# A diffusion backbone layer on eight cores: modulation first, feed-forward weights loaded during attention, stages in sequence

## The chip, the cores and the metric

The kernel runs on the 8 cores of one Trainium2 chip. All cores run the same program on their own data, and no core waits for another. The metric is the device time of the slowest core. Three timed runs of the kernel before gave a median of 1117.15 us (1115.68 to 1117.38).

## The reference, cut to what matters

One layer is applied to context tokens (32 requests of 256 tokens) and to latent tokens (4 requests of 1024). Each core has 1024 context tokens (four requests, "prompt" below) and 512 latent tokens of its own; it also needs keys and values of the other 512 latents of its request.

```python
shift_a, scale_a, gate_a, shift_f, scale_f, gate_f = split(silu(cond) @ w_mod + b_mod, 6)
h = rms(x, g_attn_pre) * (1 + scale_a) + shift_a
cq, ckv, kr, u, v = split(h @ w_in)              # 256, 128, 32, 512, 512 columns
u, v = gelu(u), gelu(v)
q = rms(cq, g_q) @ w_uq                          # 8 heads of 64 + 32 rotary columns
ckv = rms(ckv, g_kv)
k, val = ckv @ w_ukv                             # 8 heads: 64 key and 64 value columns
# latents: q and kr are rotated, 256 cached keys stand before the 1024 latent ones
attn = softmax(q k^T / sqrt(96)) val             # latents 1280 keys, context 256
sgu = u * (mix_128x128(layernorm(v)) + b_sgu)    # 8 channel groups of 64
x = x + gate_a * rms([attn, sgu] @ w_o, g_attn_post)
h = rms(x, g_ffn_pre) * (1 + scale_f) + shift_f
x = x + gate_f * rms(relu(h @ w_ff1)**2 @ w_ff2, g_ffn_post)
```

The model width is 1024, the hidden width of the feed-forward part 4096. Each condition (context, and the latent request's own) has its six modulation vectors. Outputs are x of both kinds, and ckv and kr of the context tokens. Inputs and outputs are f32; the matmul operands are bf16.

## The kernel before, in words

Every operation goes through a small recorder: KB.op, KB.group and KB.dma (L86 to L119) give each one semaphore waits for the last writer of what it reads and the last users of what it writes. Each engine runs its instructions in the order in which the program writes them; the order of the code is thus the order of every queue. All operations are issued from helper lines, so the profile shows TensorE's matmuls at L207 and transposes at L210, ScalarE's activations at L190, and VectorE's operations at L193 (two tensors), L198 or L197 (scalars), L201 (scalar and tensor) and L204 (copies). Loads that turn f32 into bf16 are issued from GpSimd (POOL), all others from SyncE (SP).

**First modulation** (emit_mod L318, called L405 to L423). w_mod comes in 12 chunks of 512 columns; chunks 0 to 5 make shift, scale and gate of the attention part. Two buffers hold chunks. For each condition eight matmuls take the conditioning column, copied out to 128 columns (srep), as weights, so that every partition holds the same row. VectorE adds the bias, and for shift and scale takes the diagonal out by four products with an identity and a sum. Between the chunks stand the operations of the rotary tables (rope_gen L339) and the loads of w_in, w_uq, w_ukv, w_sgu and w_o. A barrier ends the stage (L442).

**Fronts** (front_A L475, front_B L484). A front takes 512 tokens in four tiles of 128: load, sum of squares on ScalarE (Square), root, scaling on VectorE; then transposes, projection by w_in, norms of cq and ckv, gelus of u and v, layernorm of v. The rotary key has projections of its own, twice eight matmuls of 512 columns with padded weights. The other half's front makes keys only, the own half's is full. All token tiles stay in SBUF (x1, 12 tiles), and their loads go out well before they are used.

**Attention** (L615). V is built by build_V, K by build_K head by head (L599). A step of the latent attention takes one tile of 128 keys and 512 queries:

```python
act(pt[:, 0:nq], psf(b)[:, 0:nq], AF.Exp, ["ps%d" % b], [ptn], scale=ATTN_SCALE)
kb.group("pe", [mm(psf(pacc)[:, 0:nq], lw_of(h, kt), pt[:, 0:nq], kt == 0, kt == nkt - 1),
                mm(psf(pden)[:, 0:nq], ones_bf[:, :], pt[:, 0:nq], kt == 0, kt == nkt - 1)],
```

The second product, with ones, gives the sums of the softmax; normalise (L618) takes the reciprocal on VectorE (L626) and multiplies. Prompt attention has 256 queries and 256 keys a request, and one exp for both key tiles.

**Gating and output** (sgu_and_out L703). Mixer products and bias products for all groups, a product with u, the projection by w_o, post norm, gate and residual.

**Order in the middle.** Latent fronts, latent attention, front_A of prompt group 0, sgu_and_out of the latents; then for each of two prompt groups front_B, V, two attentions, front_A of the next group, sgu_and_out (L744 to L760).

**Second modulation and weights** (L762 to L815). A barrier, then chunks 6 to 11 through one buffer (emit_mod2 L787), with the loads of w_ff1 and w_ff2 between them (wgroup_dma L783), then a barrier.

**Feed-forward** (ff1 L852, ff2 L862, tail L870). Six groups of 256 tokens, 32 steps each: eight matmuls of 256 columns, Relu, square, four matmuls of 512 columns. At step 10 of a group the next one's statistics are made (prep_stats L828), at steps 14 to 21 its transposes.

## Time and profile before

| quantity | value |
|---|---|
| timed runs, median | 1117.15 us |
| profiled execution, span of the slowest core | 1119.7 us |
| span of the eight cores in it | 1090.8 to 1119.7 us |
| TensorE busy (matmuls) | 744.6 us, 67% |
| TensorE weight loads (beside the matmuls) | 409.8 us, 37% |
| VectorE busy | 435.2 us, 39% |
| ScalarE busy | 345.3 us, 31% |
| GpSimd busy | 81.6 us, 7% |
| DMA | 58.05 MB in 38608 packets, mean 52 GB/s |

The span runs from the first to the last recorded instruction of the slowest core in one profiled execution; the durations below come from it, and its span stands 2.5 us above the median of the timed runs. A busy share is a mean over stages that differ, so the stages are read one by one, by windows of the trace. "Granted clock" (PEclk) is the share of TensorE's full speed that it had in a window. A group of instructions is written as output<-inputs with the program's names; after a bar stand busy time and the mean of one in ns, after the second bar the idle time ahead of them on their engine, with what ended it.

### The profile page before, as it was taken

To read this page: it belongs to the slowest core of one execution; us is meant where nothing else is said; L and a number is where in the kernel's file an instruction comes from. 1 tells how busy PE (TensorE), PEld (TensorE's weight loads), DVE (VectorE), ACT (ScalarE), POOL (GpSimd) and SP (SyncE) were. 2 spreads that over 40 slices of the span, in tenths; PEclk is the share of its full clock that TensorE was granted. 3 is DMA by queue.
4 is the path that set the end of the run, shared out by engine and by line. 5 is a ranking of instruction groups with operands and counts; after the bars stand their busy time and mean duration, and the time that the engine had idled before them with its cause. 6 is when DMAs were issued, how large, how long until landed. Compare 5 with 4: busy or idle time off the path is not lost.

```text
span 1119.7 us, 14484 instructions; the slowest of 8 cores (1090.8 to 1119.7 us)
## 1 busy us (share of the span) xinstructions
PE 744.6 (67%) x4097; PEld 409.8 (37%) x4097; DVE 435.2 (39%) x775; ACT 345.3 (31%) x815; POOL 81.6 (7%) x131
## 2 busy tenths in 40 slices
PE   2224158577767766667671242249999999999995
PEld 1001044122233333332340010027666665656663
DVE  2447231645654157531762123013242424242423
ACT  0000244444534454335421000024243433324322
POOL 3002000011101100010102001200000000000000
PEclk9566568779988865869576556559999999999998
DMA  8997700000000200000003999994000100000000
GB/s 140 167 141 110 230 14 1 0 1 1 1 1 1 88 1 1 1 13 1 1 1 60 162 156 144 151 164 84 2 39 1 39 1 39 2 38 2 31 8 39
DMA packets 38608, 58.05 MB, mean 52 GB/s; under 512 B 4322, under 2 KB 26244, under 8 KB 38532
## 3 DMA queue, kind: packets, MB, share of 16 engines
q0 software_dynamic: 29104, 35.41, 22.1%
q1 hardware_dynamic: 9428, 21.72, 6.9%
q8 instruction: 37, 0.61, 0.2%
q14 instruction: 39, 0.32, 0.1%
HBM read 85.58 MB, written 6.95 MB: 83 GB/s over the span
## 4 chain that ended last, share of the span: by engine, by line
PE 53%; DMA 17%; DVE 11%; ACT 9%; issue 7%; POOL 0%; ACTq 0%; DVEq 0%; SPq 0%; POOLq 0%
PE psb L207 51%; DMA wm<-w_mod 16%; ACT junk L190 3%; ACT PT L190 2%; DVE rec L626 2%; PE psb L210 2%; DVE hT L193 2%; DMA x<-xs 1%; ACT stat L190 1%; DVE xq L197 1%; DVE vn L193 1%; ACT L190 1%; DVE h2T L193 1%; DVE KTh L204 1%; ACT hT L190 1%
## 5 line engine op out<-in xcount | busy, mean ns | idle before, releaser
L207 PE MATMUL psb<-w_bf,hid 128*128 128x512 bf16 x768 | 198.8, 382 | 11.2 <-DVE xn L193 6.3
L207 PE MATMUL psb<-h2T,w_bf 128*128 128x256 bf16 x1536 | 201.8, 276 | 0.9 <-ACT h2T L190 0.9
L207 PE MATMUL psb<-wm,srep 128*128 128x512 bf16 x192 | 70.5, 549 | 171.1 <-DMA wm<-w_mod 164.6
L207 PEld LDWEIGHTS psb<-h2T,w_bf 128*128 128x128 bf16 x1536 | 151.8, 99 | 60.6 <-issue 2.2
L193 DVE TENSOR_TENSOR hid<-rl 128x256 bf16<-128x256 f32 x192 | 80.7, 425 | 222.1 <-PE psb L207 135.1
L190 ACT ACTIVATE rl<-psb 128x256 f32<-128x256 f32 x192 | 73.1, 384 | 223.0 <-PE psb L207 175.2
L207 PEld LDWEIGHTS psb<-wm,srep 128*128 128x128 bf16 x192 | 24.5, 132 | 216.6 <-issue 212.5
L207 PEld LDWEIGHTS psb<-w_bf,hid 128*128 128x128 bf16 x768 | 73.2, 98 | 64.1 <-issue 15.9
L190 ACT ACTIVATE PT<-psb 128x512 bf16<-128x512 f32 x112 | 65.4, 596 | 57.7 <-PE psb L207 54.7
L207 PE MATMUL psb<-PT,Vt 128*128 128x512 bf16 (+1 forms) x144 | 57.3, 398 | 28.2 <-ACT PT L190 13.7
L193 DVE TENSOR_TENSOR mrow<-psb,bm 128x512 f32<-128x512 f32 x24 | 16.6, 691 | 144.4 <-PE psb L207 143.4
L626 DVE RECIPROCAL rec<-psb 64x256 f32<-64x256 f32 (+1 forms) x24 | 54.8, 2284 | 18.8 <-PE psb L207 18.4
L190 ACT ACTIVATE junk<-psb 128x512 bf16<-128x512 f32 (+2 forms) x76 | 37.5, 494 | 69.6 <-PE psb L207 66.7
L207 PE MATMUL psb<-PT,ones_bf 128*128 128x512 bf16 (+1 forms) x144 | 58.3, 405 | 0.0
L190 ACT ACTIVATE xn<-x 128x1024 bf16<-128x1024 f32 x12 | 12.6, 1053 | 147.0 <-DVE G_f L193 146.4
L207 PE MATMUL psb<-w_in_bf,hT 128*128 128x416 bf16 (+2 forms) x224 | 49.5, 392 | 3.2 <-DVE hT L198 3.2
L207 PE MATMUL psb<-xq,KTh 96*128 96x512 bf16 (+1 forms) x144 | 50.0, 408 | 0.0
L207 PE MATMUL psb<-w_o_bf,hT 128*128 128x512 bf16 x192 | 43.7, 387 | 6.7 <-DVE hT L193 5.6
L190 ACT ACT_TABLE_LOAD x10 | 12.8, 1283 | 105.1 <-DVE tmpa L193 49.3
L207 PEld LDWEIGHTS psb<-PT,Vt 128*128 128x128 bf16 x144 | 16.4, 114 | 72.1 <-issue 68.0
L204 POOL COPY KTh<-krT 32x256 bf16<-32x256 bf16 (+1 forms) x40 | 21.8, 564 | 203.7 <-DVE KTh L204 115.0
L204 DVE CAST KTh<-psb 64x512 bf16<-64x512 f32 (+1 forms) x32 | 19.7, 616 | 39.6 <-PE psb L207 38.0
(158 smaller groups left out, 819.8 us busy)
## 6 DMA issues: line engine op xcount, KB each, us to landing
w_bf<-w_ff POOLq DMA_DIRECT2D x16, 1024.0 KB, 28.9
wm<-w_mod POOLq DMA_DIRECT2D x12, 1024.0 KB, 16.1
x<-xs SPq DMA_DIRECT2D x8, 512.0 KB, 13.1
x<-xp SPq DMA_DIRECT2D x8, 512.0 KB, 5.0
yp<-x SPq DMA_DIRECT2D x8, 512.0 KB, 2.6
bm<-b_mod SPq DMA_DIRECT2D x12, 256.0 KB, 9.0
w_in_bf<-w_in POOLq DMA_DIRECT2D x1, 2880.0 KB, 51.5
w_o_bf<-w_o POOLq DMA_DIRECT2D x1, 2048.0 KB, 26.2
```

Source lines behind the costliest of these rows:

```text
L190: return kb.op("act", lambda e: e.activation(out=out, in_=in_, func=func, **kw), reads, writes)
L193: return kb.op(eng, lambda e: e.tensor_tensor(out=out, in0=in0, in1=in1, op=op), reads, writes)
L197: return kb.op(eng, lambda e: e.tensor_scalar(out=out, in0=in0, scalar1=s1, scalar2=None, op0=op0), reads, writes)
L204: return kb.op(eng, lambda e: e.tensor_copy(out, in_), reads, writes)
L207: return lambda e: e.matmul(out, lhsT, rhs, start=start, stop=stop)
L210: return lambda e: e.transpose(out, in_, ident)
L626: kb.op("dve", lambda e: e.reciprocal(out=rec[po:po + 64, 0:nq], in_=den), reads=["ps%d" % pden], writes=["rec%d" % (h % 2)])
```

## The change

**Weights** come from the host in the order in which they are stored in SBUF, so that a partition reads one long row: w_mod as 12 chunks, w_in in two parts, w_ff1 and w_ff2 together as 32 tiles wf of 2048 columns. All SBUF addresses are given by hand.

**Modulation.** The chunk buffers are three. A chunk does both conditions in eight matmuls of 32 weight columns, four column groups side by side in the output rows; a copy and four small f32 products with a selection matrix sum them into columns. Gate rows for all partitions are made from columns by an f32 product with ones (gate_rows). Chunks 0 to 3 come before the fronts of the latents, chunks 4 to 11 between these and the latent attention.

**Fronts** use two token buffers xf: tile t+2 is loaded after tile t is scaled. The rotary key is rotated on VectorE, with tokens in partitions; its own projections are gone. The layernorm's roots stand after each pair of gelus.

**Attention.** V tiles hold columns of ones between the heads of a pair, and one product gives both values and sums. K is built for a head pair at a time. One exp takes 1024 columns over two PSUM banks. The reciprocal is Ln and Exp on ScalarE.

**Output.** Mixers write 64 rows each; the bias comes in by a VectorE operation; the norm and gate go in place in PSUM on 1024 columns; the new x is written to DRAM (x1d) and read again by the feed-forward part through five buffers (load_xr).

**Feed-forward weights** are loaded by POOL into places that come free: tiles 0 to 5 at the end of modulation, 6 to 9 after the latent output, 10 to 19 after the second prompt front, 20 to 31 after the second prompt attention.

**Order.** Each stage ends in the code before the next one begins; only the first two token loads of the next front go out ahead.

```diff
-                    fns.append(mm(psf(pden)[:, 0:nq], ones_bf[:, :], pt[:, kt * nq:(kt + 1) * nq], kt == 0, kt == nkt - 1))
...
-    front_A(xs[512:1024, :], [4, 5, 6, 7])
-    front_B([4, 5, 6, 7], 1, False, 768, 512, None)
-    front_A(xs[0:512, :], [0, 1, 2, 3])
-    front_B([0, 1, 2, 3], 1, True, 256, 0, None)
-    build_V(list(range(10)), lambda kt: kt * 128)
-    attention(0, 512, 0, 1280, 0, 0)
-    front_A(xp[0:512, :], [4, 5, 6, 7])
-    sgu_and_out([0, 1, 2, 3], 1, None)
     for g in range(2):
-        slots = [4 + 4 * g + t for t in range(4)]
-        front_B(slots, 0, True, 0, None, g * 512)
-        build_V([0, 1, 2, 3], lambda kt: kt * 128)
-        for j in range(2):
-            attention(j * 256, 256, j * 256, 256, 2 * j, j * 256)
         if g == 0:
-            front_A(xp[512:1024, :], [8, 9, 10, 11])
-        sgu_and_out(slots, 0, None)
...
-    mod2_dma(6)
-    wgroup_dma(0)
-    for j in range(6, 12):
-        emit_mod2(j)
-        if j + 1 < 12:
-            mod2_dma(j + 1)
-        wgroup_dma(j - 5)
-    wgroup_dma(7)
...
+    spots = [r0 + 4096 * i for i in range(6)] + [e1 + 4096 * i for i in range(4)] + [e2 + 4096 * i for i in range(10)] \
+        + [e3 + 4096 * i for i in range(4)] + [e4 + 4096 * i for i in range(8)]
...
+    wf = [at("wf%d" % i, [128, 2048], BF16, spots[i]) for i in range(32)]
+    def wf_dma(i, *old):
+        kb.dma("pool", wf[i][:], w_ff[i], "wf.%d" % i, True, writes=kb.names(*old) if old else [])
...
+    def mod_dma(j):
+        kb.dma("pool", wm[j % 3][:], w_mod[j], "wm%d" % (j % 3), True)
...
+    def emit_mod(j, bank):
+        w = wm[j % 3]
+        fns = [mm(psf(bank)[32 * (kc % 4):32 * (kc % 4) + 32, :], sTp[:, kc, :], w[:, kc, :], kc < 4, kc >= 4) for kc in range(8)]
+        kb.group("pe", fns, reads=["sTp", "wm%d" % (j % 3)], writes=["ps%d" % bank])
+        r = mr[j % 2]
+        cp("dve", r[:], psf(bank), ["ps%d" % bank], ["mr%d" % (j % 2)])
+        kb.group("pe", [mm(psf(bank)[:, 2 * a:2 * a + 2], r[:, a * 128:(a + 1) * 128], sel[:], True, True) for a in range(4)],
+                 reads=["mr%d" % (j % 2), "sel"], writes=["ps%d" % bank])
+        tt("dve", mcol[:, 4 * j:4 * j + 4, :], psf(bank)[:, 0:8].rearrange("p (a c) -> p a c", c=2),
+           cv[:, CB + 4 * j:CB + 4 * j + 4].unsqueeze(2).to_broadcast([128, 4, 2]), ALU.add, ["ps%d" % bank, "cv"], ["mcol.%d" % (j // 2)])
...
+    def gate_rows(dst, dname, which, c, bank, dg, dgname):
+        for half in range(2):
+            tt("dve", dg, ident_f[:].unsqueeze(1).to_broadcast([128, 4, 128]),
+               gcol[:, which, c, 4 * half:4 * half + 4].unsqueeze(2).to_broadcast([128, 4, 128]), ALU.mult,
+               ["ident_f", "gcol%d" % which], [dgname])
+            kb.group("pe", [mm(psf(bank), ones_f[:], dg.rearrange("p a b -> p (a b)"), True, True)], reads=["ones_f", dgname], writes=["ps%d" % bank])
+            cp("act", dst[:, half * 512:half * 512 + 512], psf(bank), ["ps%d" % bank], [dname])
...
+    def front(src, c, full, sb, ks, kcol, rsel, out_row0, banks):
+        rot = itertools.cycle(banks)
+        XN = ["xn%d.%d" % (sb, t) for t in range(4)]
+        own = ["uT%d" % sb] + ["vn%d.%d" % (sb, t) for t in range(4)]
+        for t in range(4):
+            xt, xr = xf[t % 2], "xf%d" % (t % 2)
+            act(xn[sb][:, t, :], xt[:], AF.Square, [xr], [XN[t], "fs%d" % t] + own, accum_out=stat[:, t:t + 1])
+            rstd_from(stat[:, 4 + t:5 + t], stat[:, t:t + 1], 1.0 / D, ["fs%d" % t], ["fr%d" % t])
+            ts("dve", xn[sb][:, t, :], xt[:], stat[:, 4 + t:5 + t], None, ALU.mult, None, [xr, "fr%d" % t, XN[t]], [XN[t]])
+            if t + 2 < 4:
+                load_xf(src, t + 2)
...
+            tt("dve", w[0], k4[:, :, :, 0], cs_, ALU.mult, krn + ["rtok"], ["rw0"])
+            tt("dve", w[1], k4[:, :, :, 1], sn_, ALU.mult, krn + ["rtok"], ["rw1"])
+            tt("dve", o4[:, :, :, 0], w[0], w[1], ALU.subtract, ["rw0", "rw1"], tms)
...
+            act(g, psf(b), AF.Gelu_apprx_tanh, ["ps%d" % b], [gn])
+            kb.op("dve", lambda e, g=g, t=t: e.bn_stats(out=stat[:, 160 + 6 * t:166 + 6 * t], in_=g), reads=[gn], writes=["bn%d" % t])
+            kb.op("dve", lambda e, t=t: e.bn_aggr(out=stat[:, 184 + 2 * t:186 + 2 * t], in_=stat[:, 160 + 6 * t:166 + 6 * t]), reads=["bn%d" % t], writes=["mv%d" % t])
+            if t % 2 == 1:
+                v2 = stat[:, 184 + 2 * (t - 1):184 + 2 * (t + 1)].rearrange("p (t two) -> p t two", two=2)[:, :, 1]
+                rstd_from(stat[:, 192 + t - 1:192 + t + 1], v2, 1.0, ["mv%d" % (t - 1), "mv%d" % t], ["vr%d" % (t // 2)])
...
+    def lw_of(h, k):
+        o = (h // 2) * 192 + (h % 2) * 64
+        return vt(k)[:, o:o + 128]
...
+    def build_K(hp, ks, k0, n, slots, bank):
+        kb.group("pe", [mm(psf(bank)[:, 0:n], w_ukv_bf[:, 0, 2 * hp:2 * hp + 2, :], ckvT[ks][:, k0:k0 + n], True, True)],
+                 reads=["w_ukv"] + ["ck%d.%d" % (ks, i) for i in range(k0 // 256, (k0 + n + 255) // 256)], writes=["ps%d" % bank])
+        for e in range(2):
+            buf, c0 = slots[e]
+            cp("dve", KT[buf][0:64, c0:c0 + n], psf(bank)[64 * e:64 * e + 64, 0:n], ["ps%d" % bank], ["KT%d.n" % buf])
...
+        no, do = 64 * e, 64 * (1 - e)
+        r = rec[(h // 2) % 2]
+        rn = "rec%d.%d" % ((h // 2) % 2, e)
+        act(r[no:no + 64, :], psf(acc)[do:do + 64, :], AF.Ln, ["ps%d" % acc], [rn])
+        act(r[no:no + 64, :], r[no:no + 64, :], AF.Exp, [rn], [rn], scale=-1.0)
+        tt("dve", cat[no:no + 64, h // 2, :], psf(acc)[no:no + 64, :], r[no:no + 64, :], ALU.mult, ["ps%d" % acc, rn], ["cat.%d" % (h // 2)])
...
+            act(PT[s % 3][:], psq[w][:], AF.Exp, wn, ["PT%d" % (s % 3)], scale=ATTN_SCALE)
+            pv(s)
+            h = of_head(s)
+            if h is not None:
+                normalise(h)
...
+    def out_stage(sb, src, row0, banks):
...
+        for k in range(4):
+            b = next(rot)
...
+                   for j in range(4) for e in range(2)]
+            kb.group("pe", fns, reads=["vn%d.%d" % (sb, t) for t in range(4)] + ["wsguT"], writes=["ps%d" % b])
+            m3 = psf(b).rearrange("p (j q) -> p j q", j=4)
+            stt("dve", m3, m3, cv[:, CGS + k:CGS + k + 1], biasT[:, k, :].unsqueeze(1).to_broadcast([128, 4, 128]),
+                ALU.mult, ALU.add, ["ps%d" % b, "cv", "biasT"], ["ps%d" % b])
+            tt("dve", cat[:, 4 + k, :], psf(b), uT[sb][:, k, :], ALU.mult, ["ps%d" % b, "uT%d" % sb], ["cat.%d" % (4 + k)])
+            yield
...
         for t in range(4):
+            w = 1 + t % 2 if len(banks) > 2 else 0
...
+            ti_ = row0 // 128 + t
+            s = ti_ % 3
             for half in range(2):
+                kb.group("pe", [mm(psq[w][:, half * 512:half * 512 + 512], cat[:, kc, t * 128:(t + 1) * 128], w_o_bf[:, kc, half * 512:half * 512 + 512], kc == 0, kc == 7)
+                                for kc in range(8)], reads=cr + ["w_o"], writes=[wn[half]])
+            act(junk[:], psq[w][:], AF.Square, wn, ["junk", "os%d" % (t % 2)], accum_out=stat[:, 200 + t:201 + t])
+            rstd_from(stat[:, 204 + t:205 + t], stat[:, 200 + t:201 + t], 1.0 / D, ["os%d" % (t % 2)], ["or%d" % (t % 2)])
+            stt("dve", psq[w][:], psq[w][:], stat[:, 204 + t:205 + t], Gt[:], ALU.mult, ALU.mult, wn + ["or%d" % (t % 2), "Gt"], wn)
+            tt("dve", xo[s][:], xo[s][:], psq[w][:], ALU.add, ["xo%d" % s] + wn, ["xo%d" % s])
+            kb.dma("sp", x1d[row0 + t * 128:row0 + (t + 1) * 128, :], xo[s][:], "xo%d" % s, False, writes=["x1d.%d" % ti_])
+            if t + 3 < 4:
+                load_xo(src, row0, t + 3)
...
+    emit_mod(0, 0)
+    mod_dma(3)
+    kb.dma("pool", w_inB_bf[:], w_inB, "w_inB", True)
+    kb.dma("pool", w_uq_bf[:].rearrange("p c h d -> p c (h d)"), w_uq, "w_uq", True)
+    kb.dma("pool", w_uq_prt[:], w_uqp, "w_uq_prt", True)
+    kb.dma("pool", w_ukv_bf[:].rearrange("p a h d -> p (a h d)"), w_ukv, "w_ukv", True)
+    kb.dma("pool", wsguT[:], w_sgu, "wsguT", True)
+    emit_mod(1, 1)
+    rope_tables()
+    emit_mod(2, 0)
+    mod_dma(4)
+    mod_dma(5)
+    emit_mod(3, 1)
+    mod_done(0)
+    kb.dma("pool", w_o_bf[:], w_o, "w_o", True)
+    mod_dma(6)
+    run(front(xoth, 1, False, 1, 0, 768, 1, None, ALLB))
...
+    load_xf(xown, 0)
+    load_xf(xown, 1)
+    run(front(xown, 1, True, 0, 0, 256, 0, None, ALLB))
...
+    emit_mod(4, 0)
+    emit_mod(5, 1)
+    mod_dma(7)
+    mod_dma(8)
+    gate_col(0)
...
+    gate_rows(Gt, "Gt", 0, 1, 0, dg, "rec0.0")
+    for j in range(6, 12):
+        emit_mod(j, j % 2)
+        if j + 3 < 12:
+            mod_dma(j + 3)
+    mod_done(1)
+    gate_col(1)
...
+    kb.barrier(exclude=("wf.", "w_o"))
+    for i in range(6):
+        wf_dma(i, "wm")
+    for t in range(3):
+        load_xo(xown, 0, t)
+    load_xf(xp[0:512, :], 0)
+    load_xf(xp[0:512, :], 1)
+    run(attn_sample())
+    run(out_stage(0, xown, 0, ALLB))
+    gate_rows(Gt, "Gt", 0, 0, 0, dg, "rec0.0")
+    for i in range(6, 10):
+        wf_dma(i, "CT", "ST", "w_uq_prt", "w_uq_swp", "Vt.4", "Vt.5", "Vt.6", "Vt.7", "Vt.8", "Vt.9")
...
     for g in range(2):
+        src = xp[g * 512:(g + 1) * 512, :]
+        sb = (g + 1) % 2
+        run(front(src, 0, True, sb, 1, 0, None, g * 512, ALLB))
+        for t in range(3):
+            load_xo(src, 512 + g * 512, t)
         if g == 0:
+            load_xf(xp[512:1024, :], 0)
+            load_xf(xp[512:1024, :], 1)
+        else:
+            for i in range(10, 20):
+                wf_dma(i, *e2n)
+        run(attn_prompt(sb, 1))
+        if g == 1:
+            for i in range(20, 24):
+                wf_dma(i, *e3n)
+            for i in range(24, 32):
+                wf_dma(i, *e4n)
+        run(out_stage(sb, src, 512 + g * 512, ALLB))
...
+    xr = [at("xr%d" % i, [128, D], F32, e6 + 4096 * i) for i in range(5)]
+    kb.barrier(exclude=("wf.",))
+    for c in (1, 0):
+        gate_rows(G_f[c], "G_f%d" % c, 1, c, 0, dgf[:], "dgf")
...
+        kb.dma("sp", xr[n % 5][:], x1d[n * 128:(n + 1) * 128, :], "xr%d" % (n % 5), True, reads=["x1d.%d" % n])
+    for n in range(4):
+        load_xr(n)
...
+        for n in (2 * sg + 4, 2 * sg + 5):
+            if n < 12:
+                load_xr(n)
...
```

## Rows read from the trace of the kernel before

**Rows 1.** --windows of the eight stages: start:end, length, busy (x count) by engine, PEclk, DMA, GB/s

```profile
0.00:136.30 136.30, 36.98 (x111) 13.72 (x111) 58.34 (x123) 12.86 (x18) 21.44 (x41) 0.68 0.90 152
136.30:198.75 62.45, 43.85 (x241) 25.79 (x242) 16.71 (x32) 28.82 (x77) 2.33 (x8) 0.77 0.08 28
198.75:232.40 33.65, 18.30 (x49) 5.03 (x48) 23.15 (x37) 10.91 (x22) 1.25 (x1) 0.66 0.00 1
232.40:318.20 85.80, 68.55 (x259) 20.67 (x258) 46.86 (x46) 47.51 (x81) 8.73 (x7) 0.95 0.00 1
318.20:349.00 30.80, 21.68 (x130) 12.39 (x130) 19.26 (x25) 10.39 (x30) 2.53 (x2) 0.83 0.00 1
349.00:593.70 244.70, 170.85 (x817) 87.37 (x815) 117.39 (x187) 103.44 (x250) 24.32 (x48) 0.72 0.04 12
593.70:752.15 158.45, 39.56 (x113) 13.78 (x113) 31.62 (x72) 8.06 (x18) 20.96 (x24) 0.59 0.98 143
752.15:1119.70 367.55, 344.85 (x2384) 231.10 (x2384) 121.82 (x256) 123.32 (x322) 0.00 (x0) 0.97 0.09 27
```

**Rows 2.** the page's chain that ended last, by line, as shares of the span

```profile
PE psb L207 51%; DMA wm<-w_mod 16%; ACT junk L190 3%; ACT PT L190 2%; DVE rec L626 2%; PE psb L210 2%; DVE hT L193 2%; DMA x<-xs 1%; ACT stat L190 1%; DVE xq L197 1%; DVE vn L193 1%; ACT L190 1%; DVE h2T L193 1%; DVE KTh L204 1%; ACT hT L190 1%
```

**Rows 3.** --windows of three stretches with loads, columns as in rows 1

```profile
126.00:130.00 4.00, 0.37 (x2) 0.14 (x2) 0.29 (x1) 1.62 (x3) 0.00 (x0) 0.50 1.00 359
600.00:735.00 135.00, 31.75 (x83) 10.93 (x84) 24.22 (x60) 0.00 (x0) 18.44 (x22) 0.58 1.01 148
752.00:764.00 12.00, 11.85 (x81) 8.57 (x82) 3.23 (x8) 3.07 (x8) 0.00 (x0) 0.84 1.18 210
```

**Rows 4.** --timeline of TensorE at the start: start us, us, operation, count

```profile
11.57 0.50 PEld L207 LDWEIGHTS psb<-ident_f,rows 18*128 18x128 f32 x2 [11.57 <-issue]
37.12 6.25 PE L207 MATMUL psb<-wm,srep 128*128 128x512 bf16 x16 [11.09 <-DMA wm<-w_mod]
```

**Rows 5.** the page's DMA issues: count, KB each, median us to landing

```profile
x<-xs SPq DMA_DIRECT2D x8, 512.0 KB, 13.1
x<-xp SPq DMA_DIRECT2D x8, 512.0 KB, 5.0
```

**Rows 6.** --lines --by-form of ScalarE: count | busy us, mean ns | idle before

```profile
L190 ACT ACTIVATE PT<-psb 128x512 bf16<-128x512 f32 x112 | 65.4, 596 | 57.7 <-PE psb L207 54.7
L190 ACT ACTIVATE xn<-x 128x1024 bf16<-128x1024 f32 x12 | 12.6, 1053 | 147.0 <-DVE G_f L193 146.4
L190 ACT ACTIVATE rec<-rec 64x256 f32<-64x256 f32 x16 | 6.6, 412 | 1.7 <-ACT rec L190 0.4
L190 ACT ACT_TABLE_LOAD x10 | 12.8, 1283 | 105.1 <-DVE tmpa L193 49.3 <-DVE kf L204 26.3 <-PE psb L207 20.1
```

**Rows 7.** --lines --by-form of VectorE

```profile
L626 DVE RECIPROCAL rec<-psb 64x512 f32<-64x512 f32 x8 | 26.8, 3351 | 8.1 <-PE psb L207 8.0
L204 DVE CAST KTh<-psb 64x512 bf16<-64x512 f32 x24 | 16.4, 683 | 38.8 <-PE psb L207 38.0
L201 DVE SCALAR_TENSOR_TENSOR gv<-psb,stat,G_a 128x512 f32<-128x512 f32 x24 | 18.0, 748 | 10.1 <-ACT stat L190 10.1
```

**Rows 8.** --timeline of ScalarE, one pair of key tiles in latent attention

```profile
248.38 1.30 ACT L190 ACTIVATE PT<-psb 128x512 bf16<-128x512 f32 x2 [0.40 <-PE psb L207]
```

**Rows 9.** --lines --by-form of TensorE, the products with ones

```profile
L207 PE MATMUL psb<-PT,ones_bf 128*128 128x512 bf16 x80 | 31.6, 395 | 0.0
```

**Rows 10.** --timeline of TensorE, end of the latent output projection and behind it

```profile
345.54 3.61 PE L207 MATMUL psb<-w_o_bf,hT 128*128 128x512 bf16 x16 [0.37 <-DVE gv L201]
348.99 0.61 PE L210 MATMUL psb<-ident_bf,xq 128*128 128x128 bf16 x8
```

**Rows 11.** --timeline of VectorE and ScalarE in feed-forward, first tail, next statistics

```profile
820.92 1.60 DVE L201 SCALAR_TENSOR_TENSOR x<-h2T,stat,x 128x512 f32<-128x512 f32 x2
827.57 1.05 ACT L190 ACTIVATE xn<-x 128x1024 bf16<-128x1024 f32 x1
```

1058 lines of the change are left out of this document (472 added, 586 removed).

## Prediction

> **What bounds the kernel now.** I read the busy time by stage first, then the chain of waits, then the DMA rates. By stage [rows 1] the span of 1119.7 us has eight parts: 136.3 us to the first transposes, 62.45 for the two latent fronts, 33.65 in which q, V and the first K are built, 85.8 of latent attention, 30.8 of gating and output projection, 244.7 for the two prompt groups, 158.45 in which the second modulation is made and the feed-forward weights come in, 367.55 of feed-forward. The reader is to see three regimes. In parts one and seven the DMA share is 0.90 and 0.98 and TensorE is busy a quarter of the time: they are bound by loads. In the last one TensorE is busy 344.85 of 367.55 us at a granted clock of 0.97: it is bound by matmuls. Between them the DMA stands nearly still (share 0.00 to 0.08) and the engines wait for one another. The chain of waits puts 16% of the span on the loads of w_mod alone [rows 2]. So the large gain is to load the feed-forward weights while the DMA is idle; the question is what the rest gives back.
>
> **Part by part.** Each stage gets its time after.
>
> *Start to first transposes, 136.3 now.* The broadcast loads of bias, gate and layernorm vectors go (by their shapes 2.6 MB at the start alone), and the other half's front starts as soon as modulation chunk 3 is in. In front of it on the POOL queue stand three chunks of 1.05 MB and the first 0.85 MB of the input projection; with it 5.05 MB written as bf16. At 148 GB/s, the rate of the long load stage [rows 3], that is 34 us; 1.4 MB of f32 on SP at 359 GB/s [rows 3] adds 4, the start 3: chunk 3 lands at 41. A chunk on TensorE is now eight matmuls of 512 columns for both conditions at once; sixteen took 6.25 us [rows 4], so 3.1; then a copy (0.7) and four small f32 products, whose eight weight loads take 0.25 us each [rows 4], 2.0; with the waits 6.5. The rope tables, some thirty VectorE operations of at most 512 columns between chunks 1 and 2 (14 us), end at about 40, before chunk 3. At 48 VectorE is free to scale the first token tile, and only that releases the load of tile 2, since there are two x buffers instead of four slots. Such a load takes 5.0 us, and 13.1 where others queue beside it [rows 5]; here they do, for the last two tiles I take 7. Square (1.05 us [rows 6]), root and scaling follow: transposes at 61. Bounds 52 (loads twice as quick) and 72 (13 us a tile).
>
> *The two fronts, 62.45 now.* Gone are the separate k-rope products, 32 matmuls of 512 columns (7 to 12 us by the clock; 9). New on the path: six small rope operations on VectorE in each front (3), the late tiles 2 and 3 of the own half with Square, root and scaling (11; today all four lie ready), and two more switches of activation tables a front, since the roots of the gating layernorm now stand between the gelus, 1.28 us each [rows 6], mostly beside matmuls (1.5). 62.45 - 9 + 3 + 11 + 1.5 = 69, between 60 and 80. The Trainium skill (ScalarE: Activation LUTs, What ACT_TABLE_LOAD costs) speaks against this edit: a switch to another set costs a drain on top of the load, about 2.66 us together. By that the six added switches of all fronts would cost 16 us of ScalarE instead of 7.7, and the sum would be some 4 us higher; the row has the load alone.
>
> *The other eight chunks, new here.* They follow the own front, at 130. Chunks 4 to 6 are in by then; chunk 7 is only asked for when chunk 4 has been used, and the gate rows stand in front of chunk 6. With three buffers a chunk costs the larger of its load (1.05 MB at 148: 7.1 us) and its 6.5 us on TensorE. Five loads, the tail of the last, the memsets of V and the barrier: 183, so 53. Bounds 40 and 60. The Trainium skill (TensorE: Matmul & The Clock Gate, Part 3: Packing small matmuls) says that products of 32 weight columns in different column groups run side by side; the eight would then take about 0.9 us, only the loads would count, and the sum would be some 8 us lower. No row of before has such a product; rival (b) has the case.
>
> *q, V, K, 33.65 now.* q-rope is done for four heads at once: 2 x (2 + 4) VectorE operations of 512 columns instead of 24; V is ten copies on two engines, K of the first pair six copies at 0.68 [rows 7]. VectorE: 2.8 for q, 8.3 rope, 3.5 V, 2 for the shared rope rows, 3.6 K: 20 (16 to 26).
>
> *Latent attention, 85.8 now.* A pair of key tiles takes 1.70 us: two exps, 1.30, and a wait of 0.40 for TensorE [rows 8]; 80 products with ones make 31.6 us of TensorE [rows 9]. These go, because columns of ones inside V give the sum in the same product. Reciprocals (3.35 us [rows 7]) become Ln and Exp on ScalarE. TensorE's part of a pair falls from six matmuls to four, 1.35 to 0.90 us by 16 in 3.61 [rows 10], so ScalarE decides: one exp over 1024 columns. The trace has 0.596 for 512 and 1.05 for 1024 from SBUF [rows 6]; I take 1.13 with the gap, 40 times, 45. Ln and Exp on 64x512: 0.41 for 256 columns [rows 6], so 0.65 each, 8 heads, 10.5. TensorE would be busy 60% and may drop to its low level now and then: 6 more. 62 in all; bounds 52 (exps at 1.06, no gaps) and 73 (1.2 GHz throughout: 2048 columns, 1.71 a step).
>
> *Gating and output, 30.8 now.* 32 mixer products instead of 128, but two VectorE operations a group, 1.44 together: 6 us before the projection can start. It takes 14 us, and twice 1.5 for a pair of banks (ScalarE 2.1 and VectorE 2.85 a tile, by 0.748 for a half [rows 7]). 23.5 (20 to 27).
>
> *The prompt groups, 244.7 now.* Today the next group's tokens are normalised before the output projection: the transposes follow the last projection without a gap [rows 10]. In sequence that is gone. Behind the last projection come ScalarE's root and VectorE's two operations (5 us); in group 0 the gate rows, twice a build, a product and a copy (6); then Square, scaling, the loads of tiles 2 and 3 (4), their Square and scaling: TensorE idle for 22 us in group 0, 14 in group 1. From transposes on: 5 for these, 7.5 for the first projection, 5.5 to the transposed queries, 15.5 for gate and value columns, 12 to the first score (VectorE copies), 20 for eight heads on ScalarE at 2.5 each, 6 and 16.5 for gating and output, partly side by side: 90 with a little slack. 22 + 90 + 14 + 90 = 216; bounds 195 (gaps of 10, 88 each) and 240.
>
> *The stage between, 158.45 now.* What is left: the last tile's operations 5, its write to DRAM 3, the barrier, four gate half-rows at 2.6 (10.5), statistics and transposes as today, 10. 28.5; the f32 products of 512 columns have no row: bounded by 0.4 (one pass) and 1.7 us (four passes at the low level) each, the stage by 22 and 36. The weights: tiles 10 to 31, 11.5 MB, are released from the second prompt front on, at about 437; at 148 GB/s they are in by 515, and feed-forward wants tile n at 528 + 1.75n. Hidden, with 65 us to spare for the last.
>
> *Feed-forward, 367.55 now.* The same matmuls. The tokens come back from DRAM: two loads go out behind the tail's last operation (820.92 [rows 11]) and its output write, and the Squares want them at 827.57 and a little over 1 us later [rows 11]. A load of 5.0 us [rows 5] just fits. 367.5, up to 380 if each of four groups waits 3 us.
>
> Sum: 61 + 69 + 53 + 20 + 62 + 23.5 + 216 + 28.5 + 367.5 = 900.5. The timed runs have their median at 1117.15 beside the profiled span of 1119.7, 2.5 lower: **898 us**.
>
> On the loads: they now read 16 KB in a row instead of 2. 148 GB/s were written while all cores loaded; at 752 to 764, the end of the loads, 210 [rows 3]. At 180 the first stage gains 7 us and the eight chunks 5; below 148 nothing in the change pushes them.
>
> **Rivals.** (a) *The sequence costs more than I count*: each change of stage leaves TensorE at its low level, and its products then set the pace. For it: the middle parts run at 0.66 to 0.83 already [rows 1]. Against it: there ScalarE and VectorE decide. Latent attention 73, prompt groups 240, fronts 80: 945. (b) *Chunks overlap, loads run at 180*: first stage 52, eight chunks 40, latent attention 55: 870; with prompt gaps of 10, 853. For it: 210 GB/s in one row; against: only where loading ends. (c) *The background load isn't one*: POOL's queue is in order, and a tile that waits for the last reader of its place holds all behind it. If none went out before the barrier (499), 16.8 MB would take 113 us, the last tile would land at 612 and is wanted at 582: 30 us more, 928. Against it: POOL has little else to do, and the first six places are free before attention. (d) *Slower*: feed-forward runs at 1.2 instead of 2.4 GHz. Its 192 steps of 4096 columns take 328 us at the high level and 328 more at the low one: 1226. It decides where over two thirds of the part run low, which eats the 219 us gained. For it: the part starts behind an idle stretch. Against it: so it does today, and has 0.97 [rows 1].
>
> **How the numbers follow.** Forecast 0.70, (a) 0.11, (b) 0.13, (c) 0.04, (d) 0.02. The bounds of the stages add up to 76 us below and 94 above; half of them, since they won't all fall on one side, gives 860 to 945, and (b) takes the lower end to 852: a range of 852 to 945. 0.2% is about what a measurement can tell from no change. Faster 0.97, since only (d) reaches 1117 at all; within 0.2% 0.01; slower 0.02.
>
> **What would show it.** First transposes near 61 us, first score near 203; no wait of TensorE for w_mod after 183; exps of 1024 columns at 1.05 to 1.15 us; TensorE idle some 22 and 14 us ahead of the prompt groups' transposes; feed-forward beginning near 530 and lasting 367 without a wait for wf. It would be wrong if feed-forward waits for weights or for xr, if TensorE and not ScalarE sets the attention step, or if modulation ends before 165 or after 195.

## The result, and where the time went

The changed kernel takes 993.32 us (median of four runs, 991.86 to 995.38) where the kernel before takes 1117.27 beside it: a ratio of 0.8896 with a 95% interval of 0.8879 to 0.8912. It is faster, as forecast, but by 124 us and not by 219. The profiled execution has a span of 991.0 us on its slowest core; the forecast for that was 900.5. Its eight cores span 972.0 to 991.0 us, and each trace below is of the slowest core of one execution: a difference of a few us between the spans of two traces says little, the same stretch compared in both says more. All times are medians of fast runs: two executions, one of the kernel with one root for the layernorm (1012.66 us) and one of the kernel before (1154.21 us), ran with a lower granted clock on one die and are left out.

The first view is the same as in [rows 1], the busy time by stage, with the stages of the forecast (start:end and length; busy time and count of TensorE, its weight loads, VectorE, ScalarE and GpSimd; granted clock, DMA share, GB/s).

```profile
0.00:68.26 68.26, 11.54 (x64) 7.83 (x65) 19.05 (x50) 12.55 (x24) 12.53 (x33) 1.00 0.95 167
68.26:153.24 84.98, 39.70 (x229) 24.78 (x230) 26.95 (x80) 31.97 (x80) 0.00 (x0) 0.71 0.41 82
153.24:201.51 48.27, 26.94 (x132) 16.50 (x133) 12.64 (x28) 1.19 (x2) 6.59 (x6) 0.50 0.65 110
201.51:227.12 25.61, 11.62 (x30) 3.11 (x31) 19.37 (x31) 5.34 (x9) 2.12 (x4) 0.63 0.67 164
227.12:289.88 62.76, 46.37 (x170) 15.25 (x170) 15.80 (x26) 48.12 (x54) 1.06 (x2) 0.90 0.15 26
289.88:315.64 25.76, 16.79 (x97) 7.43 (x96) 12.55 (x15) 6.16 (x14) 2.12 (x4) 0.87 0.58 102
315.64:577.93 262.29, 142.20 (x660) 69.61 (x660) 99.51 (x169) 107.56 (x214) 6.34 (x12) 0.69 0.28 71
577.93:622.18 44.25, 11.00 (x25) 3.20 (x25) 8.00 (x9) 10.76 (x22) 3.70 (x7) 0.54 0.76 173
622.18:991.00 368.82, 346.53 (x2384) 231.50 (x2384) 121.86 (x256) 123.22 (x322) 1.58 (x3) 0.97 0.11 35
```

| stage | before, us | forecast, us | measured, us | off by |
|---|---|---|---|---|
| start to first transposes | 136.3 | 61 | 68.3 | +7 |
| two latent fronts | 62.5 | 69 | 85.0 | +16 |
| other eight chunks | (in stage seven) | 53 | 48.3 | -5 |
| q, V, K | 33.7 | 20 | 25.6 | +6 |
| latent attention | 85.8 | 62 | 62.8 | +1 |
| gating and output | 30.8 | 23.5 | 25.8 | +2 |
| two prompt groups | 244.7 | 216 | 262.3 | +46 |
| stage between | 158.5 | 28.5 | 44.3 | +16 |
| feed-forward | 367.6 | 367.5 | 368.8 | +1 |

The prompt groups became longer than before the change, and three stages, the latent fronts, the prompt groups and the stage between, hold 78 of the 90 us that are missing. The largest term came as forecast: feed-forward runs at 0.97 of the clock and waits for no weight tile (waits of TensorE from 620 us to the end, us in total, times, longest):

```profile
PE psq L200 <- DVE xn L184: 6.3, 5, 1.3
PE psq L200 <- DVE stat L917: 5.4, 5, 1.3
PE psq L200 <- ACT h2T L181: 0.9, 1, 0.9
PE psq L203 <- ACT h2T L181: 0.4, 1, 0.4
```

ScalarE's forms (count, busy us, mean ns, idle before) show the exps at 1.02 us for 1024 columns, where the forecast took 1.13 with the gap and expected to see 1.05 to 1.15, and 16 table loads where the kernel before has 10:

```profile
L181 ACT ACTIVATE PT<-psq 128x1024 bf16<-128x1024 f32 x56 | 56.0, 1022 | 30.5 <-PE psq L200 30.0
...
L181 ACT ACT_TABLE_LOAD x16 | 20.5, 1283 | 64.4 <-DVE kf L197 22.6 <-PE psq L200 20.8 <-DVE stat L543 8.2
```

The loads at the start run at 183 GB/s; rival (b) took 180, the forecast the 148 of [rows 3].

```profile
13.00:46.00 33.00, 8.79 (x52) 6.02 (x56) 12.53 (x39) 7.76 (x14) 4.80 (x9) 1.00 1.01 183
```

Where the 46 us of the prompt groups lie is seen in TensorE's timeline of group 0 (start us, us, operation, count, idle before it and what ended that): 32.3 us from the transposes to the end of the value products at 373.1, then 21.8 to the first scores, 30.9 to the mixers, 26.0 to the end of the output projection, 15.7 to the next transposes. The forecast had 33.5, 12, 20, 22.5 and 14 for these five parts. In group 1 the second part takes 21.7 and the third 30.5, so the two groups lose 19.5 us up to the first scores and 21.4 us in the heads.

```profile
340.82 3.57 PE L203 MATMUL psq<-ident_bf,xn 128*128 128x128 bf16 x32 [13.22 <-DVE xn L188]
...
366.02 7.07 PE L200 MATMUL psq<-w_inB_bf,hT 128*128 128x512 bf16 x32
...
381.99 5.55 PE L200 MATMUL psq<-cqnT,w_uq_bf 128*96 128x512 bf16 x12 [8.03 <-DVE qT L197]
...
394.88 1.91 PE L200 MATMUL psq<-qT,KT 96*128 96x256 bf16 x8
...
425.82 1.92 PE L200 MATMUL psq<-wsguT,vn 128*64 128x128 bf16 x32
...
467.54 3.57 PE L203 MATMUL psq<-ident_bf,xn 128*128 128x128 bf16 x32 [15.73 <-DVE xn L188]
```

### The profile page after: what moved, and what is told of

Same layout as the page of the kernel before. It is cut to its first block, busy times and chain, and to the rows that moved or that the text cites. A ratio compares the mean times of both kernels' runs of the same rounds, so it can differ in the third digit from the quotient of the medians.

```text
span 991.0 us, 13144 instructions; the slowest of 8 cores (972.0 to 991.0 us)
## 1 busy us (share of the span) xinstructions
PE 652.7 (66%) x3786; PEld 379.2 (38%) x3786; DVE 335.7 (34%) x660; ACT 346.9 (35%) x741; POOL 36.0 (4%) x71
## 3 DMA queue, kind: packets, MB, share of 16 engines
q1 hardware_dynamic: 12256, 34.60, 10.1%
## 4 chain that ended last, share of the span: by engine, by line
PE 54%; DMA 15%; ACT 11%; DVE 11%; issue 7%; DVEq 0%; ACTq 0%; SPq 0%; POOLq 0%
PE psq L200 52%; DMA wm<-w_mod 6%; DMA xf<-xs 5%; ACT PT L181 3%; DMA x1d<-xo 3%; PE psq L203 2%; ACT rec L181 2%; DVE KT L197 2%; ACT junk L181 2%; ACT stat L181 1%; DVE psq L192 1%; ACT xn L181 1%; DMA xf<-xp 1%; DVE h2T L184 1%; DMA xo<-xp 1%
## 5 line engine op out<-in xcount | busy, mean ns | idle before, releaser
L200 PE MATMUL psq<-wf,hid 128*128 128x512 bf16 x768 | 199.4, 382 | 11.7 <-DVE xn L184 6.3
L200 PE MATMUL psq<-h2T,wf 128*128 128x256 bf16 x1536 | 202.7, 277 | 1.0 <-ACT h2T L181 0.9
L200 PEld LDWEIGHTS psq<-h2T,wf 128*128 128x128 bf16 x1536 | 152.1, 99 | 61.8 <-issue 3.8
L181 ACT ACTIVATE rl<-psq 128x256 f32<-128x256 f32 x192 | 72.9, 383 | 224.7 <-PE psq L200 176.6
L200 PEld LDWEIGHTS psq<-wf,hid 128*128 128x128 bf16 x768 | 73.3, 98 | 64.9 <-issue 16.7
L203 PE MATMUL psq<-ident_bf,xn 128*128 128x128 bf16 x224 | 28.1, 276 | 80.6 <-DVE xn L188 79.0
L181 ACT ACTIVATE PT<-psq 128x1024 bf16<-128x1024 f32 x56 | 56.0, 1022 | 30.5 <-PE psq L200 30.0
L200 PE MATMUL psq<-w_o_bf,cat 128*128 128x512 bf16 x192 | 48.0, 414 | 25.0 <-DVE cat L184 20.7
L181 ACT ACTIVATE junk<-psq 128x256 bf16<-128x256 f32 (+3 forms) x64 | 35.5, 555 | 78.2 <-PE psq L200 75.1
L203 PEld LDWEIGHTS psq<-ident_bf,xn 128*128 128x128 bf16 x224 | 22.3, 126 | 86.7 <-issue 85.8
L200 PE MATMUL psq<-qT,KT 96*128 96x512 bf16 (+1 forms) x144 | 43.3, 420 | 1.6 <-DVE KT L197 1.6
L200 PEld LDWEIGHTS psq<-sel,mr 128*128 128x128 f32 x96 | 21.4, 328 | 34.4 <-issue 34.4
## 6 DMA issues: line engine op xcount, KB each, us to landing
xf<-xs SPq DMA_DIRECT2D x8, 512.0 KB, 15.1
```

Of the source, the lines that this page charges most:

```text
L181: return kb.op("act", lambda e: e.activation(out=out, in_=in_, func=func, **kw), reads, writes)
L200: return lambda e: e.matmul(out, lhsT, rhs, start=start, stop=stop)
L203: return lambda e: e.transpose(out, in_, ident)
```

## The experiments

Every kernel below is the changed kernel with the edit shown; its time is a median, and the ratio stands against the kernel before on the same chip. "Off" is against the 993.3 us of the changed kernel.

**Ln one head later.** 965.54 us, ratio 0.8641 (0.8619 to 0.8662): 28 us off.

```diff
-        yield from steps(8, score, pv, lambda h: h)
+        yield from steps(8, score, pv, lambda h: h - 1 if h else None)
+        normalise(7)
```

> The changed kernel with one edit: in prompt attention the Ln, Exp and product of head h are issued one head later, behind the exp of head h+1. In the changed kernel a head takes 3.83 us there, and ScalarE stands idle 1.47 us of it in front of Ln, which waits for the product with V. Theory A (order): ScalarE's queue puts the next exp behind a Ln that waits for TensorE; with Ln one head later the wait goes and a head takes ScalarE's own 2.35 us (1.02 + 0.59 + 0.63 and gaps), so 8 heads save 11 to 12 us a group, 22 in all: 993 to about 971. Theory B (clock): TensorE at its low level sets the pace of a head, with some 2 us of products and the semaphores between; then a head stays above 3.4 us and the time is 986 or more.

Theory A holds. ScalarE in the changed kernel, one head of prompt attention: behind the exp it waits 1.47 us for the product with V, since Ln of the same head is next in its queue.

```profile
402.45 0.59 ACT L181 ACTIVATE rec<-psq 64x512 f32<-64x512 f32 x1 [1.47 <-PE psq L200]
...
403.78 1.02 ACT L181 ACTIVATE PT<-psq 128x1024 bf16<-128x1024 f32 x1
406.27 0.59 ACT L181 ACTIVATE rec<-psq 64x512 f32<-64x512 f32 x1 [1.47 <-PE psq L200]
```

And with the edit, in ScalarE's and TensorE's timelines: no wait, a head in 2.38 us instead of 3.82.

```profile
399.87 0.59 ACT L181 ACTIVATE rec<-psq 64x512 f32<-64x512 f32 x1
...
401.20 1.02 ACT L181 ACTIVATE PT<-psq 128x1024 bf16<-128x1024 f32 x1
402.25 0.59 ACT L181 ACTIVATE rec<-psq 64x512 f32<-64x512 f32 x1
...
404.97 0.60 PE L200 MATMUL psq<-PT,VtA 128*128 128x256 bf16 x4 [1.35 <-ACT PT L181]
...
407.35 1.01 PE L200 MATMUL psq<-PT,VtA 128*128 128x256 bf16 x4 [1.35 <-ACT PT L181]
```

First scores to mixers is 19.3 us there in both groups (393.73 to 413.07 in group 0), against 30.9 and 30.5, and 20 in the forecast. That is 22.8 of the 28 us; the rest lies in no single stretch. Theory B is out: the granted clock of the stretch was 0.50 in both groups, and rose to 0.68 and 0.59 by the change of order alone. A head takes 2.38 us whether the four products with V run at the higher level (0.60 us) or at the lower one (1.01 us), so the clock did not set the pace.

**Weights behind the token tiles.** 975.32 us, 0.8742 (0.8717 to 0.8767): 18 us off.

```diff
-    mod_dma(4)
-    mod_dma(5)
...
-    kb.dma("pool", w_o_bf[:], w_o, "w_o", True)
-    mod_dma(6)
...
+    f = front(xown, 1, True, 0, 0, 256, 0, None, ALLB)
+    for _ in range(4):
+        next(f)                     # the own front's four tiles
+    mod_dma(4, ["fr3"])             # waits for the fourth tile's sum
+    mod_dma(5)
+    mod_dma(6)
+    kb.dma("pool", w_o_bf[:], w_o, "w_o", True)
+    run(f)
```

> The changed kernel with one edit: modulation chunks 4 to 6 and w_o are asked for only when the fourth token tile of the own latent front has been summed on ScalarE; nothing else moves. In the changed kernel the loads of token tiles take 11 to 16 us beside these weights, and TensorE stands idle 18.5 and 25.9 us ahead of the transposes of the two fronts. Theory A (place): the weights take the DMA engines from the tiles without need, since the DMA stands nearly idle from 105 to 153 us; tiles then land in 5 to 7 us, the first transposes stand at 60 to 64 us instead of 68, the own ones at 85 to 92 instead of 108, and the time falls by 14 to 22 us to 971 to 979. Theory B (volume): the bytes have to come in anyway before the chunks can be used; chunk 4 then starts no earlier than 150 us and the time stays within 4 us of 993.

Theory A holds for the own front. TensorE's transposes of the two latent fronts in the changed kernel, then with the edit:

```profile
68.26 3.57 PE L203 MATMUL psq<-ident_bf,xn 128*128 128x128 bf16 x32 [18.46 <-DVE xn L188]
...
108.09 3.57 PE L203 MATMUL psq<-ident_bf,xn 128*128 128x128 bf16 x32 [25.85 <-DVE xn L188]
```

```profile
67.84 3.57 PE L203 MATMUL psq<-ident_bf,xn 128*128 128x128 bf16 x32 [18.39 <-DVE xn L188]
...
92.61 3.57 PE L203 MATMUL psq<-ident_bf,xn 128*128 128x128 bf16 x32 [10.66 <-DVE xn L188]
```

The first ones did not move (67.8; 60 to 64 was expected), because the second part of w_in and the small weights still stood in front of the tiles; in the kernel with five edits below, which holds these too, they stand at 58.7. A token tile takes 7.5 us to land in the median, where it took 15.1. The first use of chunk 4 came at 136.95 instead of 153.24, and from chunk 4 to chunk 11 it is 39.4 us as before: the bytes that were held back come in while the changed kernel has the DMA engines idle (DMA share 0.00 from 105 to 153 us).

**Fourth residual tile early.** 985.82 us, 0.8829 (0.8793 to 0.8865): 7.5 us off.

```diff
+            kb.dma("sp", xf[0][:], src[384:512, :], "xf0", True)   # group 1, ahead of its attention
...
-            if t + 3 < 4:
+            if t + 3 < 4 and row0 != 1024:
                 load_xo(src, row0, t + 3)
```

> The changed kernel with one edit: the fourth residual tile of prompt group 1 is loaded early into a token buffer that is free by then, instead of behind the first x1d write on SP's queue. In the changed kernel that load goes out at 578.8 us, the writes of tiles 1 and 2 stand behind it, the last addition waits 5.5 us for it, and the last write lands at 598.4; feed-forward's first product is at 622.2. Theory A (queue): SP's in-order queue makes the chain; without the load the last addition ends near 582.5 and the time falls by 5 to 8 us, to 985 to 988. Theory B (engines): the background loads hold the DMA engines, so the writes land no earlier; the time stays within 2 us of 993.

Theory A holds. In the changed kernel's stage between, SP and VectorE read:

```profile
570.79 0.33 SPq L119 DMA_DIRECT2D x1d<-xo  x1
...
572.82 1.22 DVE L184 TENSOR_TENSOR xo<-xo,psq 128x1024 f32<-128x1024 f32 x1
...
578.82 0.33 SPq L119 DMA_DIRECT2D xo<-xp  x1
...
579.24 9.17 SPq L119 DMA_DIRECT2D x1d<-xo  x3
...
579.98 1.29 DVE L192 SCALAR_TENSOR_TENSOR psq<-psq,stat,Gt 128x1024 f32<-128x1024 f32 x1 [0.84 <-ACT stat L181]
586.80 1.22 DVE L184 TENSOR_TENSOR xo<-xo,psq 128x1024 f32<-128x1024 f32 x1 [5.53 <-DMA xo<-xp]
...
598.40 2.58 SPq L119 DMA_DIRECT2D xr<-x1d  x4
```

The first write of a new x goes out at 570.8. The load of the fourth residual tile is next in SP's queue, and waits until that write has left its buffer, at 578.8. The second tile was ready at 574.0, but its write stands behind the load; the last addition, ready at 581, waits for the load until 586.8; the barrier waits for the last write until 598.4. With the edit the last addition starts at 580.9 instead of 586.8, and its write lands at 588.4: 6.3 us behind the addition's end, where it took 10.4.

**No background load.** 1014.31 us, 0.9089 (0.9049 to 0.9129): 21 us more.

```diff
-    for i in range(6):              # and the other early loads of wf likewise
-        wf_dma(i, "wm")
...
     kb.barrier(exclude=("wf.",))
+    for i in range(32):
+        wf_dma(i)
```

> The changed kernel with no background load: all 32 feed-forward weight tiles are asked for behind the last barrier, which ends at 598 us in the changed kernel. Theory A (loads outrun use for a while): at the 183 GB/s of the start a tile takes 2.9 us and at the 148 GB/s of the kernel before 3.5; the tile n is wanted at 622 + 1.75n, so the last one is 18 to 36 us late and the time is 1011 to 1029, less what earlier stages gain without loads beside them (up to 8). The kernel before's 158 us stage was then long because nothing ran beside its loads, not for want of a background. Theory B (the background carries the gain): the whole 16.8 MB stand on the path, some 95 to 113 us, and the time is above 1070.

Theory A holds. Feed-forward's first product stood at 607.9, 14 us earlier than in the changed kernel (up to 8 were expected), and TensorE then waited 25 times for a weight tile (waits of TensorE):

```profile
PE psq L200 <- DMA wf<-w_ff: 28.3, 25, 2.0
```

The stage between, in the same kernel, has the same order in SP's queue, but no addition and no later write waits for the load in it: the first write leaves its buffer in 2.7 us, and the last one lands 3.0 us after the addition (SP's and VectorE's instructions).

```profile
569.30 0.33 SPq L119 DMA_DIRECT2D x1d<-xo  x1
...
571.96 0.33 SPq L119 DMA_DIRECT2D xo<-xp  x1
...
579.88 1.22 DVE L184 TENSOR_TENSOR xo<-xo,psq 128x1024 f32<-128x1024 f32 x1
...
584.13 3.02 SPq L119 DMA_DIRECT2D xr<-x1d  x4
```

Without the background feed-forward takes 405.9 us, 37 more, and what stands ahead of it 14 us less: the background is worth 21 us of the 158 that the stage between had before. What the rest of that gain is due to was not taken apart. In this kernel and the changed one the second modulation no longer stands in this stage, between the weights; here the loads also run beside feed-forward's first steps.

**q, V and K among the projections.** First spread over gate and value products: 988.65 us, 0.8856 (0.8819 to 0.8893), 5 us off.

```diff
-        run(front(src, 0, True, sb, 1, 0, None, g * 512, ALLB))
...
+        f = front(src, 0, True, sb, 1, 0, None, g * 512, ALLB)
+        for _ in range(18):         # up to the transposed queries
+            next(f)
+        run(build_prompt(sb, 1), f) # one piece of each in turn
```

> The changed kernel with one edit: in the prompt groups the products and copies for q, V and K stand between the gate and value projections instead of behind them, and half of K's copies go to ScalarE. In the changed kernel 22 us pass from the last value product to the first score in each group. Theory A (place): these are copies of two engines that could run beside the 15 us of projection; the stretch falls to 6 to 9 us, the first exp waits for the layernorm's roots only, and the two groups save 26 to 30 us: about 965. Theory B (load): VectorE and ScalarE are full during the projections (gelus, statistics, table loads), so that the copies delay these as much as they gain: less than 8 us in all, 985 or more.

Theory B's number came, but the trace shows an order and no full engine. VectorE's copies of K stand behind the layernorm's scaling, which waits 2.1 us for ScalarE's root; ScalarE's copies wait 3.6 us for VectorE's, since both write the same KT; TensorE waits 5.1 us for them, and the last value products with it (timelines of the three engines):

```profile
383.04 1.20 DVE L189 TENSOR_SCALAR vn<-gv,stat 128x512 bf16<-128x512 f32 x2 [2.07 <-ACT stat L181]
...
385.73 1.28 DVE L197 CAST KT<-psq 64x512 bf16<-64x512 f32 x2
...
386.51 1.19 ACT L196 ACTIVATE KT<-psq 64x512 bf16<-64x512 f32 x2 [3.57 <-DVE KT L197]
...
387.25 1.18 PE L200 MATMUL psq<-ckvT,w_ukv_bf 128*128 128x512 bf16 x2 [5.11 <-ACT KT L196]
```

Then between the gate products alone (the edit against the one above): 979.14 us, 0.8766 (0.8736 to 0.8796), 14 us off.

```diff
-        run(build_prompt(sb, 1), f)
+        bp = build_prompt(sb, 1)
+        for _ in range(4):          # two pieces, then one gate product
+            next(bp)
+            next(bp)
+            next(f)
+        run(f)
```

> The changed kernel with q, V and K of the prompt groups built between the four gate products alone, before any value product; half of K's copies on ScalarE. (Spread over gate and value products they saved 5 us in all: the copies of K stood on ScalarE behind the layernorm's root, and the value products behind them.) Theory A (order on ScalarE): with the copies ahead of the layernorm's roots nothing waits twice; the first exp stands right behind the last root, some 8 to 12 us earlier in each group, and the time is 970 to 978. Theory B (load): VectorE and ScalarE are full in these 30 us whatever the order, and the time is 984 or more.

The time falls between the two theories, nearer to A, but the trace gives A less than that. ScalarE now begins its first exp right behind the last root:

```profile
388.07 0.20 ACT L181 ACTIVATE stat<-stat 128x2 f32<-128x2 f32 x1
388.18 1.01 ACT L181 ACTIVATE PT<-psq 128x1024 bf16<-128x1024 f32 x1
```

Yet it begins 51.6 us behind the transposes of group 0 instead of 55.2, so 3.6 us earlier and not 8 to 12: the layernorm's own chain (gelus, statistics, table loads, roots) ends later than the copies and is what the exp now waits for. From the transposes to the mixers the trace has 80.4 us instead of 85.0 in group 0, and 81.2 instead of 84.2 in group 1; that accounts for 7.6 of the 14 us. The profiled run also reached its first prompt transposes 4 us sooner, in stages that the edit does not touch.

**The sequence undone.** 973.12 us, 0.8719 (0.8692 to 0.8746): 20 us off.

```diff
+    def weave(o, f):
+        for p in "ofofooofofo":     # parts of the output stage, tiles of the next front
+            next(o if p == "o" else f)
+        run(o)
...
-    run(out_stage(0, xown, 0, ALLB))
-    gate_rows(Gt, "Gt", 0, 0, 0, dg, "rec0.0")
+    weave(out_stage(0, xown, 0, ALLB), f)
...
```

> The changed kernel with one edit: the sequence is undone at two places. The four token tiles of the next prompt front are normalised between the parts of the output stage ahead of it (two behind the first mixers, two behind the first projections), and the context gate rows are made behind the front of prompt group 0 instead of ahead of it. In the changed kernel TensorE stands idle (but for the gate rows' products) from 315.6 to 340.8 us and from 451.8 to 467.5. Theory A (the sequence is what costs): both gaps fall to 2 to 4 us, 35 us less, of which up to 6 come back as longer output stages: 960 to 968. Theory B (given back): on VectorE and ScalarE the normalising stands in front of the output stage's own operations, whose chain grows by as much; at most 12 us are saved, 981 or more.

Between the theories. The gaps of 25.2 and 15.7 us went (the first transposes stand at 315.8), but half of the gain was given back. The transposed tiles are copied by VectorE, behind the output stage's own operations (a wait of 4.57 us on TensorE's timeline), and from the transposes to the projection it takes 9.5 and 7.8 us instead of 4.5. The gate rows, now behind the layernorm, lengthen the stretch from the value products to the first scores of group 0 from 21.8 to 27.5 us. The two output stages grow by 1.3 and 3.7 us.

```profile
322.46 1.86 PE L203 MATMUL psq<-ident_bf,xn 128*128 128x128 bf16 x16 [4.57 <-DVE xo L184]
```

**Last weight tiles held.** 987.90 us, 0.8849 (0.8831 to 0.8868): 5.4 us off.

```diff
-            for i in range(24, 32):
-                wf_dma(i, *e4n)
...
     kb.barrier(exclude=("wf.",))
+    for i in range(24, 32):
+        wf_dma(i)
```

> The changed kernel with one edit: feed-forward weight tiles 24 to 31 are asked for behind the last barrier instead of beside the last output stage. In the changed kernel the write of a token tile takes 8 to 10 us there beside these loads, and the feed-forward outputs, written alone, 2.6. Theory A (the background is not free: its loads lengthen the writes and the residual load that the path waits for): the first write lands in 3 to 5 us, the fourth residual tile and the last write come earlier by 8 us or more, 983 to 986. Theory B (the path there is SP's order and the fixed time of a round trip): within 2 us of 993. Either way the held tiles land by 630 and are wanted from 664 on, so nothing is lost.

In part theory A, with a time between the two: the last write now lands 6.1 us after the addition instead of 10.4. The residual load in front of it took about as long as before (6.3 us of wait, 5.5 before), since the tiles before the 24th still ran.

**One root for the layernorm.** 987.6 us, 0.8839 (0.8801 to 0.8877): 6 us off.

```diff
-            if t % 2 == 1:
-                rstd_from(stat[:, 192 + t - 1:192 + t + 1], v2, ...)
+            if t == 3:
+                rstd_from(stat[:, 192:196], v4, ...)
```

> The changed kernel with one edit: the four gelus of the value columns stand together (two of their tiles in the buffers of the reciprocals), with one root behind them, so a full front has two activation table loads fewer. Theory A (the loads lie beside matmuls but for the last pair): the chain from the last value product to the queries' copies is shorter by 1 to 1.5 us in each of the three full fronts, 3 to 5 us in all: 988 to 990. Theory B (each switch costs 2.66 us of the path, as the Trainium skill's page ScalarE: Activation LUTs says of a load with its drain): 3 x 2 x 2.66 = 16 us, 977.

Theory A; 977 lies below the interval. In group 0 the stretch from the first value product to the first score is 26.85 us instead of 28.86; in the three full fronts 2.0, 1.8 and 2.1 us are saved, 5.9 in all. That is less than the two loads by themselves (2.57 us), though the edit also takes out one root. The Trainium skill (ScalarE: Activation LUTs, What ACT_TABLE_LOAD costs) counts 2.66 us a switch, load and drain together. That much does not show here: in the kernel with q, V and K spread, ScalarE ends a copy at 387.70 us, loads a table and begins the next gelu at 389.01, 1.3 us later. The measurement decides.

**The stage between without its round trip.** 970.43 us, 0.8696 (0.8680 to 0.8712): 23 us off, 15 more than the residual tile alone.

```diff
-    kb.barrier(exclude=("wf.",))
-    for c in (1, 0):
-        gate_rows(G_f[c], "G_f%d" % c, 1, c, 0, dgf[:], "dgf")
+    for e in kb.eng:                # wait for the last projection only
+        kb._wait(e, (kb.esem["pe"], kb.ecount["pe"]))
...
+            load_xr(0)              # during the last prompt attention
+            load_xr(1)
```

> The changed kernel with the fourth residual tile early (alone 7.5 us) and the stage between without its round trip: the first two token tiles of feed-forward are read back during the last prompt attention into a place that is free by then, the barrier is cut to a wait for TensorE's last product, and the gate rows of feed-forward are made between its first steps. In the changed kernel 44.3 us pass from the last projection to the first feed-forward product: the last addition (588.0), the landing of its write (598.4), four gate half-rows (611.3), statistics and transposes (622.2). Theory A (the chain is these waits in a row): what is left is the last tile's two VectorE operations, statistics and transposes, some 14 to 18 us; the time is 965 or less. Theory B (weights decide: the background loads go one after the other, 5.3 us each, and the last lands at 641): feed-forward starts early but waits for tiles, and the time stays above 975.

The time lies between the theories, nearer to A. The stage shrank as A says: 12.1 us from the end of the projection (579.84) to the first feed-forward product. No wait for a weight tile followed. What came back is that the gate rows cost feed-forward 6.5 us (375.3 instead of 368.8; four products of 1.10 us and 2.2 us of waits beside them), which the expectation had not counted.

```profile
572.77 7.07 PE L200 MATMUL psq<-w_o_bf,cat 128*128 128x512 bf16 x32 [1.43 <-DVE xo L184]
...
591.90 5.28 PE L200 MATMUL psq<-h2T,wf 128*128 128x256 bf16 x24 [0.91 <-ACT h2T L181]
```

**All together.** Five edits (Ln, tiles with all weights behind them, the residual tile, q, V and K, the sequence): 920.15 us, 0.8244 (0.8212 to 0.8277). With one root, the short stage between and background loads that don't wait for one another: **889.57 us**, 0.7966 (0.7950 to 0.7982), the fastest of all.

```diff
-            for i in range(10, 20):
-                wf_dma(i, *e2n)     # each writes the names of the place, so each waits for the one before
+            wf_dma(10, *e2n)
+            for i in range(11, 20):
+                wf_dma(i)
```

> The changed kernel with all edits at once: Ln one head later, weights behind the token tiles (also the second part of w_in and the small weights, held until the other half's tiles are in), fourth residual tile early, q, V and K between the gate products, the next prompt front's tiles normalised inside the output stage. Alone, three of them gave 28, 18 and 20 us. Theory A (they add up, being in different stretches): 28 + 22 (with the first transposes at 60 instead of 68) + 20 + 6 + 15 = 91, so about 902. Theory B (they share VectorE and ScalarE, and the overlap takes the same idle time as the early build): 60 us at most, 933 or more.

> All edits together: Ln one head later, weights behind the latent token tiles, q, V and K between the gate products, one root for the layernorm, the next prompt front's tiles inside the output stage, the fourth residual tile early, the stage between without its round trip, and background loads that follow one another without waiting for the one before (only the first of a batch waits for the place). Five of these together, without the one root, the short stage between and the free-running loads, took 920 us. If the stage between is worth what it is in the changed kernel (25 to 30 us) and the weights keep up, the time is 885 to 895; if the loads cannot keep up with a feed-forward that starts at about 510, it stays at 900 or more.

The first of the two lies between its theories: alone, its five edits are worth 28 + 18 + 7.5 + 14 + 20 = 88 us (the second with fewer weights held), together 73. Early copies and the woven sequence want VectorE in the same stretches; that this is the cause was not tried. One part is seen: the five edits also hold the second part of w_in and the small weights back, which was to give 4 us more. The first transposes came at 58.7 us, but the own front's at 91.8, where the smaller hold had 92.6: the held weights came in beside the own tiles instead. In the last kernel, whose time is in the range expected, feed-forward begins at 509.0 and waits for no weight tile.

## Why the prediction was wrong

**Which step failed.** "20 for eight heads on ScalarE at 2.5 each": this is ScalarE's busy time, and it was taken for the stage's. The diff shows Ln and Exp of head h ahead of the exp of head h+1; Ln waits for a product that itself waits for the exp of head h. The chain exp, product, Ln, Exp is 3.83 us a head, and the eight heads took 30.9 and 30.5 us. Moving Ln one head makes each stretch 19.3 us and removes 28 us from the run, of which these stretches hold 22.8. It is the largest single term of the miss, 21 us of 90 by the stretches; no other single edit of the changed kernel returned as much.

"12 to the first score (VectorE copies)" was 21.8 and 21.7. The term left out the layernorm's tail: TensorE waits 8.0 us at 382.0 for copies that stand behind it on both engines, then goes on in two PSUM banks. Moving the copies up gains 14 us by the median and 7.6 in the stretches, since the first exp still stands behind the last root; one root alone gains some 2 us a front.

"two more switches of activation tables a front ... mostly beside matmuls" was right in kind. The sum had 1.5 for both latent fronts; two loads and a root take 2.0 us of the path in each full front.

**The token tiles.** "for the last two tiles I take 7" and, for the own front, "the late tiles 2 and 3 ... 11": a tile took 9.8 to 28.3 us, 15.1 in the median (DMA issues: count, KB each, median us to landing), beside modulation chunks and w_o that were asked for early without being wanted early. The bound of 13 us a tile stood in the prediction, and in [rows 5]; the value taken was too low. It is most of the 23 us by which the first stage and the fronts are longer; holding the weights back returns 18 us.

```profile
wf<-w_ff POOLq DMA_DIRECT2D x32, 512.0 KB, 5.3
...
xf<-xs SPq DMA_DIRECT2D x8, 512.0 KB, 15.1
```

**The stage between.** "the last tile's operations 5, its write to DRAM 3": they took 10.1 (577.9 to 588.0) and 10.4. Both come from the background, which lengthens a write from 2.7 to 3.0 us, the forecast's own number and that of the kernel without background, to 8 and 10; SP's order then hands the first delay on to the last tile (the residual tile returns 7.5 us, and with the last eight tiles held the last write is 4.3 us shorter). The forecast asked whether the weights come in time, and not whom they stand beside. Its first reading, that the large gain is to load the weights while the DMA is idle, is worth 21 us net by the run without a background. The gate half-rows were forecast at 2.6 each and took 3.2: their f32 products take 2.05 us for 512 columns at a granted clock of 0.50 (TensorE's timeline), more than the 1.7 of the upper bound.

```profile
162.88 2.05 PE L200 MATMUL psq<-rec,ones_f 128*128 128x512 f32 x2 [1.83 <-DVE rec L184]
```

**The gaps of the sequence** were forecast at 22 and 14 us, and are 25.2 and 15.7: right. Rival (a) gave 240 us for the prompt groups and laid it to the low clock; its sign was right and its mechanism wrong in the stretch that was tried: there removing a wait took off 11 us and raised the clock, and a head takes 2.38 us at either level of the products.

**What was right.** Gating and output (23.5 and 25.8), feed-forward (367.5 and 368.8) without a wait for xr or wf, the load rate of rival (b) in the first stage. Latent attention (62 and 62.8) came out partly by luck: ScalarE is busy for 48.1 us of it, where the forecast had 55.5 for exps, Ln and Exp, and stands idle for 14.6, where it had 6 for a low clock. So did the chunks (53 and 48.3): the forecast had the larger of a load and 6.5 us on TensorE for each, but the first products of chunks 4 and 5 stand 3.9 us apart (153.24 and 157.11), and only the last two chunks wait for their load. For the chunks the row gave 3.1 us for eight products; they take 1.04:

```profile
14.20 1.04 PE L200 MATMUL psq<-wm,sTp 128*32 128x512 bf16 x8 [14.20 <-DMA wm<-w_mod]
```

The Trainium skill (TensorE: Matmul & The Clock Gate, Part 3: Packing small matmuls) has 32-column products in different column groups run side by side, from which the prediction estimated about 0.9 us for the eight; the trace agrees with its 1.04. The sum kept the row of another shape. Rival (c), a background that the path waits for, did not decide, but its reason was half there: POOL's loads went one after the other, each 5.3 us, because each is recorded as a writer of the same old names (GpSimd's timeline; the wait is for the load before).

```profile
549.20 0.53 POOL L119 DMA_DIRECT2D wf<-w_ff  x1 [5.15 <-DMA wf<-w_ff]
```

That was cover enough for a feed-forward that begins at 622 (no wait for wf).

**Left open.** The latent stage of q, V and K took 25.6 us instead of 20. VectorE is busy for 19.4 of them, and TensorE waits 7.9 us for its rotation and copies; no run here took that apart. Nor is it known why the output stage of a prompt group took 26.0 us instead of 22.5.

## What to carry to other kernels

Where an engine's queue alternates between two chains, add up the chain and not the engine: an operation that waits for the answer to the one before it is better placed one round later. Before a load is issued early, ask which load it will stand beside; a load that nobody wants yet can wait for a semaphore of the one that somebody does. A write and a reload through one in-order queue with a shared buffer pool hold up everything behind them.

## What the runs showed of the hardware

The granted clock followed the waits: 0.50 in prompt attention with a wait in each head, 0.68 and 0.59 in the two groups without. A plain load of 512 KB took 15.1 us in the median beside the casting loads at the start, 7.5 with part of these held back, and 5.0 in feed-forward. A write of 512 KB landed in 10.4 us beside background loads, in 6.1 with the last eight of these held, and in 3.0 with none. Two table loads and a root fewer shortened the path by 2.0 us; where ScalarE was busy up to a table load (1.28 us), the next activation began 1.3 us behind.
